# Router logits with tokens on partitions, a top 64 by threshold from two sorted halves, and a one-step residual, in a diffusion block with a mixture of experts

## What was changed

Residual: VectorE multiplies the PSUM halves by the gate row while ScalarE still works on the norm, and then adds to x3 in one operation for each half. The two statistics are joined in the bias of the square root. The turning of x3 starts after each half. For the last tile, ScalarE and VectorE copy the turned halves before ScalarE takes the second square.

Logits: the turned rows are the stationary side and the scaled router weights the moving side, so the logits come out with tokens on partitions and are not turned. The shift row is a VectorE product and sum and one product with ones, in place of eight products.

Top 64: each expert's 512 values lie as two halves of 256 on partitions 0 to 15 and 32 to 47. Each half gets its 64 largest, sorted, in eight rounds. The larger of the i-th of one and the i-th from the end of the other, and the least of these, is the 64th value of the whole; it is spread over the partitions. Two masks (above it, equal to it) are made with tokens on partitions; they are ranked together by eight products where there were four, and tokens equal to the threshold rank behind those above it. Slot numbers count from 1.

The diff, without the list of semaphore names:

```diff
--- before.py
+++ after.py
@@ -60,7 +60,7 @@
     cst[:, C_ONE:C_ONE + P] = 1.0
     cst[:, C_BF:C_BF + P] = np.where(i[:, None] <= i[None, :], 0.0, BIG)
     cst[:, C_BB:C_BB + P] = np.where(i[:, None] >= i[None, :], 0.0, BIG)
-    cst[:, C_IO:C_IO + CAP] = np.arange(CAP)[None, :]
+    cst[:, C_IO:C_IO + CAP] = np.arange(1, CAP + 1)[None, :]
     tpos = np.linspace(0.0, 1.0, L, dtype=np.float32)
     even_odd = np.concatenate([np.arange(0, L, 2), np.arange(1, L, 2)])
     cst[:, C_TC:C_TC + NLT] = -tpos[even_odd].reshape(NLT, P).T
@@ -242,18 +242,23 @@
 
         wr = slot(2, 2048, 2176).rearrange("p (k e) -> p k e", k=KD)
         wra = slot(2, 2176, 2304).rearrange("p (k e) -> p k e", k=KD)
-        junk = slot(4, 0, 1024)
+        junk = moe[:, 0:1024]
         x1t = yacc[:, :].rearrange("p (k t) -> p k t", k=KD)
-        lgt = fr[:, 0:512]
         lg = fr[:, 512:576].rearrange("p (c e) -> p c e", c=NLT)
         mx4 = fr[:, 576:580]
         sm4 = fr[:, 580:584]
         rc4 = fr[:, 584:588]
         aft = fr[:, 592:656].rearrange("p (c e) -> p c e", c=NLT)
-        wka = fr[:, 1024:1536]
-        wkb = fr[:, 1536:2048]
-        top8 = fr[:, 656:664]
-        mkt = fr[:, 672:736].rearrange("p (c e) -> p c e", c=NLT)
+        wka = fr[:, 1024:1280]
+        wkb = fr[:, 1280:1536]
+        tops = fr[:, 1536:1600]
+        lows = fr[:, 1600:1664]
+        best = fr[:, 1664:1728]
+        thr = fr[:, 1728:1729]
+        mk2 = fr[:, 1792:1920].rearrange("p (w c e) -> p w c e", w=2, c=NLT)
+        rk2 = fr[:, 1920:2048].rearrange("p (w c e) -> p w c e", w=2, c=NLT)
+        shp = moe[:, 1024:1152].rearrange("p (k e) -> p k e", k=KD)
+        shs = moe[:, 1152:1168]
 
 
         d_vec1, d_vec2, d_cst, d_filt = map(sem, ["d_vec1", "d_vec2", "d_cst", "d_filt"])
...
@@ -402,7 +407,6 @@
             sp.wait_ge(S["p_w"], len(DONE))
             expert_tile(4, 0)
             expert_tile(5, 0)
-            sp.wait_ge(S["a_ss2"], NLT)
             expert_tile(6, 0)
             sp.wait_ge(S["p_lg"], NLT)
             expert_tile(7, 0)
@@ -883,22 +887,26 @@
 
             def rows_turned(c):
 
-                pe.wait_ge(S["v_x1"], 2 * c + 2)
                 for g in range(2):
+                    pe.wait_ge(S["v_x1"], 2 * c + g + 1)
                     b = 2 * (c % 2) + g
                     take(b)
                     for k in range(4):
                         x = tr(B[b][:, k * P:(k + 1) * P], x3[:, c, pair_rows(4 * g + k)], idn)
                     x.then_inc(S["p_h2"], 1)
-                    users[b] = (S["a_h2"] if g else S["v_h2"], c + 1)
+
+                    by_act = g == (0 if c == NLT - 1 else 1)
+                    users[b] = (S["a_h2"] if by_act else S["v_h2"], c + 1)
 
             def logits(c):
-                pe.wait_ge(S["a_h2"], c + 1)
-                pe.wait_ge(S["v_h2"], c + 1)
+                first = "v_h2" if c < NLT - 1 else "a_h2"
+                second = "a_h2" if c < NLT - 1 else "v_h2"
                 if c == 0:
                     take(4)
                 for k in range(KD):
-                    x = mm(B[4][0:E, c * P:(c + 1) * P], wra[:, k, :], x1t[:, k, c * P:(c + 1) * P],
+                    if k % 4 == 0:
+                        pe.wait_ge(S[second if k else first], c + 1)
+                    x = mm(B[4 if c < NLT - 1 else 5][:, c * E:(c + 1) * E], x1t[:, k, c * P:(c + 1) * P], wra[:, k, :],
                            start=(k == 0), stop=(k == KD - 1))
                 x.then_inc(S["p_lg"], 1)
 
@@ -909,36 +917,34 @@
             rows_turned(2)
             pe.wait_ge(S["v_wra"], 1)
             logits(0)
+            pe.wait_ge(S["v_wra"], 2)
+            take(5)
+            mm(B[5][:, 0:E], ones, shs, start=True, stop=True).then_inc(S["p_g1"], 1)
             logits(1)
             project(3, range(KD), (1,))
-
-            take(5)
-            for k in range(KD):
-                mm(B[5][:, NLT * E:(NLT + 1) * E], aff2[:, 1, k:k + 1].to_broadcast([P, P]), wr[:, k, :],
-                   start=(k == 0), stop=(k == KD - 1))
             logits(2)
             rows_turned(3)
             logits(3)
-            pe.wait_ge(S["v_lgt"], 1)
-            for c in range(NLT):
-                x = tr(B[5][:, c * E:(c + 1) * E], lgt[0:E, c * P:(c + 1) * P], upper(E))
-            x.then_inc(S["p_lgt"], 1)
             pe.wait_ge(S["v_aft"], 1)
             take(6)
-            for c in range(NLT):
-                x = tr(B[6][0:E, c * P:(c + 1) * P], aft[:, c, :], idn)
-            x.then_inc(S["p_aft"], 1)
-
-            pe.wait_ge(S["v_mk"], 1)
             take(7)
             for c in range(NLT):
-                x = tr(B[7][:, c * E:(c + 1) * E], wka[0:E, c * P:(c + 1) * P], upper(E))
-            x.then_inc(S["p_mk"], 1)
+                x = tr(B[6 + c // 2][0:E, (c % 2) * P:(c % 2 + 1) * P], aft[:, c, :], idn)
+                if c % 2:
+                    x.then_inc(S["p_aft"], 1)
+
+            pe.wait_ge(S["v_th"], 1)
+            take(1)
+            tr(B[1][:, 0:E], thr[0:E, :].to_broadcast([E, P]), upper(E)).then_inc(S["p_th"], 1)
             pe.wait_ge(S["v_mkt"], 1)
             take(0)
-            mm(B[0][:, 0:NLT * E], cst[:, C_UP:C_UP + P], mkt, start=True, stop=False)
+            ranks = B[0][:, 0:2 * NLT * E].rearrange("p (w c e) -> p w c e", w=2, c=NLT)
+            mm(B[0][:, 0:2 * NLT * E], cst[:, C_UP:C_UP + P], mk2.rearrange("p w c e -> p (w c e)"), start=True, stop=False)
             for s in range(1, NLT):
-                x = mm(B[0][:, s * E:NLT * E], ones, mkt[:, 0:NLT - s, :], start=False, stop=(s == NLT - 1))
+                mm(ranks[:, :, s:NLT, :], ones, mk2[:, :, 0:NLT - s, :], start=False, stop=False)
+            for c in range(NLT):
+                x = mm(ranks[:, 1, :, :], ones, mk2[:, 0, c, :].unsqueeze(1).broadcast_to([P, NLT, E]),
+                       start=False, stop=(c == NLT - 1))
             x.then_inc(S["p_rk"], 1)
             pe.wait_ge(S["v_slot"], 2)
 
@@ -1213,10 +1219,10 @@
                                      scale=v2t[:, R_MLN + h:R_MLN + h + 1])
                 x.then_inc(S["a_yt"], 1)
 
-            def x1_half(c):
-
-                act.wait_ge(S["p_h2"], 2 * c + 2)
-                a.activation(x1t[:, 4:8, c * P:(c + 1) * P], B[2 * (c % 2) + 1][:, :].rearrange("p (k t) -> p k t", k=4),
+            def x1_half(c, g):
+
+                act.wait_ge(S["p_h2"], 2 * c + g + 1)
+                a.activation(x1t[:, 4 * g:4 * g + 4, c * P:(c + 1) * P], B[2 * (c % 2) + g][:, :].rearrange("p (k t) -> p k t", k=4),
                              ACT.Copy).then_inc(S["a_h2"], 1)
 
 
@@ -1226,21 +1232,27 @@
                         act.wait_ge(S["p_y"], 2 * c + half + 1)
                     else:
                         act.wait_ge(S["p_w"], len(DONE) - 1 + half)
-                    link(a.activation(junk[:, 0:CH], B[2 * c + half][:, :], ACT.Square,
-                                      accum_out=(sy if half else sst)[:, c:c + 1]))
-                a.activation(sy[:, c:c + 1], sy[:, c:c + 1], ACT.Identity, bias=sst[:, c:c + 1]).then_inc(S["a_sy"], 1)
-                act.wait_ge(S["a_sy"], c + 1)
-                a.activation(sdy[:, c:c + 1], sy[:, c:c + 1], ACT.Sqrt, scale=1.0 / D, bias=epsc).then_inc(S["a_sdy"], 1)
+                    a.activation(junk[:, 0:CH], B[2 * c + half][:, :], ACT.Square,
+                                 accum_out=(sy if half else sst)[:, c:c + 1]).then_inc(S["a_sy"], 1)
+                    act.wait_ge(S["a_sy"], 2 * c + half + 1)
+                    if half == 0:
+
+                        link(a.activation(sst[:, c:c + 1], sst[:, c:c + 1], ACT.Identity, scale=1.0 / D, bias=epsc))
+                a.activation(sdy[:, c:c + 1], sy[:, c:c + 1], ACT.Sqrt, scale=1.0 / D, bias=sst[:, c:c + 1])\
+                    .then_inc(S["a_sdy"], 1)
+                if c == NLT - 1:
+                    x1_half(c, 0)
                 act.wait_ge(S["v_x1"], 2 * c + 2)
                 link(a.activation(junk, x3[:, c, :], ACT.Square, accum_out=ss2[:, c:c + 1]))
                 a.activation(sd2[:, c:c + 1], ss2[:, c:c + 1], ACT.Sqrt, scale=1.0 / D, bias=epsc).then_inc(S["a_ss2"], 1)
                 if 1 <= c < 3:
-                    x1_half(c - 1)
+                    x1_half(c - 1, 1)
                 if c == 2:
-                    x1_half(2)
-            x1_half(NLT - 1)
+                    x1_half(2, 1)
             act.wait_ge(S["v_sub"], 1)
             a.activation(lg, lg, ACT.Exp).then_inc(S["a_exp"], 1)
+            act.wait_ge(S["p_aft"], 2)
+            a.activation(wkb[32:32 + E, :], B[7][0:E, 0:2 * P], ACT.Copy).then_inc(S["a_aft"], 1)
 
             def gathered(j):
 
@@ -1582,11 +1594,11 @@
                 times_scores(h)
             mod_rows(2)
 
-            def x1_half(c):
-
-                dve.wait_ge(S["p_h2"], 2 * c + 1)
-                v.tensor_copy(x1t[:, 0:4, c * P:(c + 1) * P], B[2 * (c % 2)][:, :].rearrange("p (k t) -> p k t", k=4))\
-                    .then_inc(S["v_h2"], 1)
```

(77 more changed lines are left out.)

## The computation

```python
        x = x + g1 * rmsnorm(y, post_norm1[li])
...
        h2 = modulated_norm(x, pre_norm2[li], sh2, sc2)
...
def ec_moe(h, w_router, w_gate, w_up, w_down):
    B, L, D = h.shape
    cap = CAP_FACTOR * L // N_EXPERTS
    aff = jax.nn.softmax((h @ w_router).astype(jnp.float32), axis=-1)
    g, idx = lax.top_k(jnp.swapaxes(aff, 1, 2), cap)
    xs = jax.vmap(lambda hb, ib: hb[ib])(h, idx)
    a = jnp.einsum('becd,edf->becf', xs, w_gate)
    u = jnp.einsum('becd,edf->becf', xs, w_up)
    ye = jnp.einsum('becf,efd->becd', jax.nn.silu(a) * u, w_down) * g[..., None].astype(h.dtype)
    return jax.vmap(lambda ib, yb: jnp.zeros((L, D), yb.dtype).at[ib.reshape(-1)].add(yb.reshape(-1, D)))(idx, ye)
```

## Baseline

| what | before |
|---|---|
| median of 3 runs | 1425.52 us (1423.54 to 1425.58) |
| time of the profiled execution | 1423.74 us |
| its span in the profile | 1421.6 us |
| TensorE busy | 1262.2 us, 89% |
| VectorE busy | 325.0 us, 23% |
| ScalarE busy | 187.7 us, 13% |
| HBM read | 453.24 MB |

### One profiled run, no edit

How to read it: one execution, slowest core, us unless ns; L and a number is a source line. 1 busy time by engine, 2 the same in 40 slices (tenths; PEclk the granted TensorE clock), 3 DMA queues, 4 the chain that set the end, 5 groups by cost and what they waited for, 6 DMA issues and landing times.

```text
span 1421.6 us, 13091 instructions
## 1 busy us (share of the span) xinstructions
PE 1262.2 (89%) x5401; PEld 555.4 (39%) x5401; DVE 325.0 (23%) x645; ACT 187.7 (13%) x378; POOL 35.2 (2%) x58
## 2 busy tenths in 40 slices
PE   5999999999994899998988979979898898898985
PEld 2444454457553534333432523423433243342331
DVE  4622500557445111020020101102002011010214
ACT  2400010013231011010110100101101010010102
POOL 2000001000000010000000000000000000000001
PEclk9999999998998899999999999999999999999998
DMA  8724331332407299999999999999999999999991
GB/s 328 269 69 168 118 117 61 118 136 101 178 2 294 95 430 427 428 427 428 428 428 428 428 429 429 428 428 428 429 430 428 428 429 428 429 429 428 427 425 67
DMA packets 44258, 455.81 MB, mean 321 GB/s; under 512 B 5864, under 2 KB 5976, under 8 KB 16322
## 3 DMA queue, kind: packets, MB, share of 16 engines
q1 hardware_dynamic: 43666, 455.18, 76.8%
q0 software_dynamic: 384, 0.07, 0.1%
q10 hardware_dynamic: 176, 0.09, 0.0%
HBM read 453.24 MB, written 2.10 MB: 320 GB/s over the span
## 4 chain that ended last, share of the span: by engine, by line
PE 62%; DMA 28%; DVE 5%; ACT 2%; issue 2%; POOL 0%; DVEq 0%; ACTq 0%; POOLq 0%
DMA ring<-in_w_exp_up 27%; PE B L1007 16%; PE B L640 6%; PE B L983 6%; PE B L984 6%; PE B L950 4%; PE B L859 4%; PE B L726 3%; PE B L1049 2%; PE B L791 2%; PE B L684 2%; PE B L551 1%; PE B L590 1%; PE B L832 1%; PE B L992 1%
## 5 line engine op out<-in xcount | busy, mean ns | idle before, releaser
L983 PE MATMUL B<-ring,moe 128*64 128x512 f32 x1024 | 470.3, 614 | 82.7 <-DMA ring<-in_w_exp_up 65.9
L984 PE MATMUL B<-ring,moe 128*64 128x512 f32 x1024 | 468.6, 615 | 0.0
L983 PEld LDWEIGHTS B<-ring,moe 128*64 128x64 f32 x1024 | 141.3, 141 | 240.2 <-issue 219.3
L1007 PE MATMUL B<-ring,moe 128*64 128x512 f32 x1008 | 220.5, 595 | 0.0
L1733 DVE TENSOR_TENSOR moe<-moe,B 64x512 f32<-64x512 f32 x64 | 43.8, 685 | 746.1 <-ACT moe L1258 744.8
L984 PEld LDWEIGHTS B<-ring,moe 128*64 128x64 f32 x1024 | 141.3, 141 | 145.5 <-issue 145.5
L1007 PEld LDWEIGHTS B<-ring,moe 128*64 128x64 f32 x1008 | 71.1, 137 | 138.1 <-issue 136.0
L1258 ACT ACTIVATE moe<-B 64x512 f32<-64x512 f32 x64 | 37.9, 592 | 526.8 <-PE B L984 525.6
L640 PE MATMUL B<-ring 128*128 128x512 f32 x192 | 85.3, 603 | 0.0
L1049 PE MATMUL B<-moe 128*128 128x512 f32 x128 | 64.4, 618 | 9.8 <-DVE yacc L1726 7.9
L950 PE MATMUL B<-moe,xl 128*128 128x128 f32 x512 | 64.8, 287 | 2.4 <-DVE moe L1711 2.4
(11 more groups left out here) (296 smaller groups left out, 840.6 us busy)
## 6 DMA issues: line engine op xcount, KB each, us to landing
ring<-in_w_exp_gate SPq DMA_DIRECT2D x64, 2048.0 KB, 25.4
ring<-in_w_exp_up SPq DMA_DIRECT2D x64, 2048.0 KB, 28.2
ring<-in_w_exp_down SPq DMA_DIRECT2D x63, 2048.0 KB, 27.0
ring<-in_w_mod SPq DMA_DIRECT2D x12, 2048.0 KB, 7.7
ring<-in_w_in SPq DMA_DIRECT2D x6, 2048.0 KB, 8.1
ring<-in_w_out SPq DMA_DIRECT2D x2, 2048.0 KB, 7.7
xl<-in_x SPq DMA_DIRECT2D x1, 2048.0 KB, 21.5
ring<-in_pos SPq DMA_DIRECT2D x1, 2048.0 KB, 25.6
```

The lines of the kernel that those rows point to most:

```text
L983: mm(gate, lhs, wg[:, k, cols], **flags)
L984: x = mm(up, lhs, wu[:, k, cols], **flags)
L1007: x = mm(B[5][CAP * half:CAP * (half + 1), :], hdt[:, q // 2, k * P + at:k * P + at + CAP], wd[:, k, half * CH:(half + 1) * CH], start=(q ...
```

## Measured

New time over old: 0.9973, so close to no change.

The changed kernel takes 1420.47 us in the median of 9 runs (1419.59 to 1423.48), the kernel before 1425.52 us (9 runs, 1421.28 to 1427.61). The ratio is 0.9973, with a 95% interval of 0.9962 to 0.9983. That is faster by 0.27% by the ratio, which is 3.8 us, and by 5.05 us as the difference of the two medians, where 9.2 us were forecast; the time lies just inside the upper end of the range that was given (1420.5 us). The profiled execution took 1423.07 us, with a span of 1420.9 us.

The account below looks back on a forecast made before the run. The prediction took a serial chain of small VectorE, ScalarE and TensorE steps as the bound, ahead of a fixed weight stream. Savings less added costs summed to 9.2 us, giving 1416.3 us, range 1412.5 to 1420.5 us.

Parts of the forecast that it names:

- The step that failed: Last projection and last logits: TensorE taken at full clock up to the search, with no charge for a lower clock.
- That the end follows the first free slot one for one: Weight ring: a fixed stream follows the first free slot, so chain time saved before the gather leaves the total in full.
- The share of 0.14: Expert weight ring: the DMA stands nearly still, at this share, until the first expert frees a slot.
- The search, 4.7 us: Top-64 search: rounds on 256 columns at about 0.42 and 0.40 us take 7.2 us, not 11.9; saved 4.7.
- four more rank products: Ranks after the search: eight more instructions, at the pace of six in 1.41 us, cost 1.9 us.
- small savings: Around the search: a shorter copy and a mask that is not turned save 0.4 us.
- The logits need no copy and no turning back, 1.4 us: Behind the logits: no 0.68 us copy, no turning back and one VectorE operation less save 1.4 us.
- The last tile's residual in one pass, 1.5 us: Last tile: two 748 ns operations become a hidden multiply and one pass, one ScalarE step less; saved 1.5 us.
- From the residual to the logits, 2.1 us: Last tile, 440.40 to 444.90 us: square, root and late copy leave the path, half the products start earlier; saved 2.1.
- The earlier tiles, 1.2 us, less 0.2: Earlier tiles' residuals, which also feed TensorE, give perhaps 1.2 us, less 0.2 for the added shift product.
- The way to end slower that was named: Gather and first expert: TensorE, idle in the search, gets a lower clock; about 1431 us; slower by over 0.2%: 0.03.

Follow-up runs that it names:

- second trace: The changed kernel run once more with no edit, to get another profile; 1421.12 us (10 runs), ratio 0.9974 against the kernel before.

## Looking back

### Why the prediction was right in its direction and wrong in its size

**The main cause.** The change shortens the serial chain between the output projection and the first expert, and the fixed stream of weights carries that to the end. But its new logits products move 16 columns where the old ones moved 128, and with them TensorE's granted clock fell from 2.4 to 1.2 GHz while the engine was busy without a gap. The stretch up to the end of the last output projection took 3.4 us longer than before in one trace and 1.7 us in another; the projection's first eight matmuls took 6.29 and 5.24 us in place of 3.70. With the same products widened to 128 columns by repeated weights the clock stayed at full speed through the projection, and the kernel took 1416.64 us, against 1421.12 us for the changed one and 1425.03 us for the kernel before. The last logits also lost 1.9 and 1.0 us against the widened kernel. That part is less surely the doing of the narrow products: with the old logits and only the search changed, the last logits were at low clock too (3.38 us, where the kernel before took 1.91).

**The step that failed.** The prediction let TensorE run at full clock up to the search, and so put the clock at nothing in the last projection and the last logits. It expected 1.0 us of gain up to the projection's end and 2.1 us from the residual to the logits. Measured in the two traces of the changed kernel were 3.4 and 1.7 us of loss in the first, and 0.3 us of loss and 0.7 us of gain in the second.

**That the end follows the first free slot one for one: right.** From the first request for a used slot of the weight ring to the landing of the last weights all six traces of this study have 883.2 to 883.6 us, whatever happened ahead of it. The share of 0.14 that was read as the DMA nearly standing still comes from a window that reaches 3.8 us past that request; from the gather to the request it was 0.00. So the DMA stood stiller than that row showed.

**The search, 4.7 us, less 1.9 us for four more rank products, and small savings: right.** The stretch from the turning of the probabilities to the gather fell from 19.57 to 16.47 us, 3.1 us. With the search alone changed, the kernel took 1422.52 us, 2.5 us under the kernel before.

**The logits need no copy and no turning back, 1.4 us: right.** The stretch from the last logits to the turned probabilities fell from 3.25 to 1.89 us.

**The last tile's residual in one pass, 1.5 us: right, a little too large.** From the end of the last projection to the last piece of the residual it took 4.50 us and takes 3.20 us, with or without the clock's fall: 1.3 us.

**From the residual to the logits, 2.1 us: wrong.** It took 4.52 us before and takes 4.82 us in the changed kernel, 3.86 in its second trace. The estimate took the products at full clock. With the widened products it is 2.90 us, so 1.6 us are there to be had, and the clock took them back in whole or in part. The order of the work was foreseen rightly, the speed of the engine in it was not.

**The earlier tiles, 1.2 us, less 0.2: wrong.** TensorE worked without a gap from 400 to 440 us in the kernel before, but for 0.6 us at the end of it; VectorE's earlier results had nothing to shorten there. With the clock at full speed, the stretch from the third tile's turning to the end of the last projection is 11.81 us against 11.80. With the slow clock it is 15.16 and 13.49 us: this is where the sum lacked a charge.

**The way to end slower that was named: the right mechanism in the wrong place.** I feared the lower clock in the gather and the first expert, from TensorE's idling in the search, and gave about 1431 us for it without working it out. The stretch from the first gather product to the first request for a used slot went from 18.46 to 17.92 us. Only in the widened kernel was it longer, 19.06 us with a granted clock of 0.85 in place of 0.88. The fall came ahead of the search, in a busy engine.

The section "Part 1: The HAM clock gate" of the Trainium skill's page TensorE: Matmul & The Clock Gate describes a gate that goes by how busy TensorE has recently been, with the low level as the state of an idle engine. By that the clock should not have fallen here, as the records show TensorE busy 5.00 of 5.00 us from 425 to 430 us while the clock was 0.80. On this point the measurement decides: with eight times the columns in the same matmuls, and TensorE just as busy, the clock was 1.00. The same section says that the moment of a transition varies between runs. The traces agree for the fall: the first eight matmuls of the slow projection took 6.29 and 5.24 us in two executions of the changed kernel, and 6.50 us in one of the changed kernel with the old search put back.

**The sum.** Forecast were 9.2 us. With the clock kept up, the path from the third tile's turning to the first used slot is 7.19 us shorter than before and the median 8.4 us lower. So 2.0 us of the forecast were missing on the path even at full clock: the 1.0 us of the earlier tiles, 0.5 us behind the residual, and 0.6 us of a gather that grew longer, where nothing was put. The changed kernel has 2.64 and 5.31 us of path in its two traces, and 5.05 and 3.9 us by the medians of the two comparisons; the clock cost 4.55 and 1.88 us of path against the widened kernel.

**What stays open.** The last part, behind the last landing, takes 51.7 to 54.0 us in code that all these kernels share, and its spread of 2 us is a large part of the differences compared here. Three traces have 53.7 to 54.0 us: both of the changed kernel and the one with the search alone. In them TensorE idled 2.7 to 2.8 us before the last weights landed, and the first products behind ran at low clock (1.06 to 1.11 us each). The other three have 51.7 to 52.2 us; there the idle time was 1.1 to 1.4 us and the products took 0.59 to 0.64 us. What makes the idle time longer was not tested. The widened kernel is among these three, so 1.5 us of its lead in the traces come from this part. Nor was it tried which of the logits ahead of the projection lets the clock fall, or whether the fall of the last logits alone would have come without it.

### What to carry to other kernels

When a product is turned round so that its moving side becomes narrow, read the granted clock and the time of the large products right behind it, also where TensorE is never idle: here most of the price was paid there, not in the narrow products. If it falls, try the moving side filled with repeated columns; here 128 in place of 16 cost 0.09 us for sixteen matmuls and gave back 4.5 us by the medians, 4.55 and 1.88 us of the path by the traces. And look where the neighbouring engine waits before a gain is counted: here an earlier input to TensorE, which worked without a gap, was worth nothing.

### What the runs showed of the hardware

- TensorE's clock fell to 1.2 GHz in a stretch with no idle time: sixteen matmuls of 128x16 took 1.86 us, the next sixteen 2.70 us, and the matmuls of 128x512 behind them ran at a granted clock of 0.50 from 429.61 to 434.50 us (429.65 to 432.60 us in the second trace), then at full speed again. That came ahead of or in the last projection in all three traces with 16-column logits, and in none of the three with 128 columns. A shorter stretch of 16 columns, sixteen matmuls in 1.85 us right behind that projection, ran at full clock in the kernel before.
- In float32 with 128x128 weights, a moving side of 16 columns is hardly cheaper than one of 128: 1.86 us against 1.95 us for sixteen matmuls at full clock.
- MAX8 and MATCH_REPLACE8 took 682 and 662 ns on 16 x 512, and 0.42 and 0.40 us on 48 x 256: half the columns on three times the partitions is 0.6 of the time. Columns and partitions were not varied one by one.
